# Attention masks by a minimum on VectorE behind the exponential, values three units behind the scores

## The chip, the cores and the metric

The program runs on all eight cores of one Trainium2 chip, one batch element a core, with no exchange between them. The time is the device time of the slowest core in microseconds. Each core has TensorE (matrix products into PSUM), ScalarE (activation functions), VectorE and GpSimd (elementwise work; GpSimd's queue POOL also issues the weight loads), and SyncE, whose queue SP issues the other DMAs.

## The reference, cut to what matters

Two layers, each with token mixing, cross-attention and a gated feed-forward block, on a sequence of 2048 with 1024 channels. Token mixing has three parts side by side: a convolution module (256 channels, 31 taps, layer norm, silu), a gated linear recurrence (256 channels, `h[t] = a[t] h[t-1] + b[t]`, a scan along the sequence) and windowed attention (8 heads of 64) in three patterns: dilation 1 with windows of 128, dilation 4 with 512, dilation 16 with 2048.

```
rel = qi - ki + n
mask = (rel >= 0) & (rel <= n) & (blk_start + ki - n >= 0)
s = jnp.where(mask[None, :, None, None], s, -jnp.inf)
p = jnp.exp(s - m);  o = (p / den) @ v
o = sum over patterns of softmax(lse) * o
```

A query sees its own block up to itself and the block before from its own position on. Both kernels leave out the maximum: they sum exp(s) v and exp(s) over all three patterns in one accumulation and divide once.

## The kernel before

Keys lie on the 128 partitions and queries along the columns, so scores come out transposed. A unit is up to 512 score columns for each of the two heads of a pair, in two PSUM banks. There are four head pairs p, and 20 units a pair (`UNITS`, line 612): first four of the pattern with dilation 16, then for each quarter m of the sequence two of dilation 1 and two of dilation 4; 80 units a layer. `unit_parts` gives the key and query slices of a unit. Nearly every 128 x 128 part is a triangle, lower (same block) or upper (block before), so each pattern has one row of masks, `MSK[:, pat, :]`.

`pe_mix` (line 720) issues, for t from 0 to 84: the scores of unit t, the values of unit t-2, and the work beside them (`pe_beside`: convolution taps, recurrence gates, layer-norm sums). `pe_scores` first multiplies the identity by the mask row into both banks (line 665), which puts 0 or -2^20 there, and adds the scores on top (line 671). `act_mix` (line 764) takes exp(0.125 s) of the unit into bfloat16 (`PP`, a ring of four, or `P2` for dilation 16; line 774). `pe_values` multiplies by the values and by 64 columns of ones (lines 690, 703), so that the denominators come out of the same product; the whole output of a quarter collects in banks 4 and 5, which `LAST` marks: units 7, 11, 15 and 19 of each pair end a quarter. Its first unit also adds the four units of dilation 16 (32 small matmuls, line 690).

`dve_mix` (line 904) evicts a finished quarter to `OS` at step `LAST`+2 (line 913), which frees the banks; `act_den` makes the reciprocal of the sums by Ln and Exp at `LAST`+3 (lines 785 to 789); VectorE divides into `QT` at `LAST`+4 (line 921). Behind them in the same step stands `dve_beside` (line 936): four tap operations (lines 975, 980) in steps 0 to 3 of a period of 18 steps, and for the period before it, in its steps 18, 19 and 20, a product (988), centring (942) with a product (992) and the scan (995), and the gate's product (1002). The scans are thus in steps 19, 37, 55 and 73. GpSimd has a few products and casts in `pool_mix`.

Every engine works strictly in this written order; semaphores tie them. The scores of unit t need the exponential of unit t-2 (two pairs of score banks), and a quarter's first values need the eviction of the quarter before. SP loads the values back in block order (`VR`, five slots). POOL loads `IDENT`, `EYE` and `MSK` during the projection, and the next weights after the last division of the layer (line 1250).

Of the kernel before, what the change touches and what calls it, by code (L numbers as in the profile page):

```python
# [9 lines left out]
ALU = mybir.AluOpType  # L10
# [9 lines left out]
HT = 1024  # L20
EPS = 1e-6
NCORES = 8

PC = {}
_o = 0
for _n, _w in [("g_mix_pre", 8), ("g_mix_post", 8), ("g_mem_pre", 8), ("g_mem_kv", 8), ("g_mem_post", 8),
# [7 lines left out]

SEMAPHORES = ["setup_sp", "setup_pool", "masks", "xin0", "xin1", "xin2", "xin3", "xin4", "sqv", "xst0", "xst1", "xre0", "xre1", "consts", "full", "sq", "rs", "h", "x",
              "y", "ynorm", "ws0", "ws1", "ws2", "ws3", "wv", "gw", "csn0", "csn1", "ones_v", "rope", "rot", "mv0", "mv1", "mv2", "mv3", "xf0", "xf1", "xf2", "vs", "vd0", "vd1",
              "vr0", "vr1", "vr2", "vr3", "vr4", "pexp", "o_out", "rinv", "attn", "diag", "glu_s", "glu", "conv", "ln", "silu",
              "bx", "bg", "lam", "lamv", "u", "ub", "gate", "decay", "beta", "a2", "sqp", "lru", "memx", "memn", "km", "vm", "pm",
              "den", "pn", "am", "bm", "wk0", "wk1", "wq0", "wq1", "wo", "ug", "halo", "tap", "gelu", "fix", "g", "wd0", "wd1", "wd2", "out"]

# [123 lines left out]
def program(nc, bk, wts, dr, sb, psum):  # L164
# [381 lines left out]
    def pool_project(pool, l):  # L546
        if l:
            for w in bk.due("pool", ("full", ("y", l - 1, "ffn_post", 1, 7))):
                pool.wait_ge(*w)
        pool_feed(pool, wts.index[("in", l, 0, 4)] + 3)  # L550
        pool.dma_start(out=WV.rearrange("p k (a c) -> p k a c", a=4), in_=dr["w_in"][l, 16:20].rearrange("a p k c -> p k a c")).then_inc(
            *bk.hit("wv", ("wv", l), by=16))
        pool.dma_start(out=IDENT, in_=dr["ident"][:, 0:128]).then_inc(*bk.hit("setup_pool", ("ident", l), by=16))
        pool.dma_start(out=EYE, in_=dr["ident"][:, 128:160]).then_inc(*bk.hit("setup_pool", ("ident", l), by=16))
        for a in range(4):
            pool.dma_start(out=GW[:, a, :], in_=dr["gw"][l, a]).then_inc(*bk.hit("gw", ("gw", l), by=16))
        pool.memset(VS.rearrange("p s a c -> p (s a c)"), 1.0).then_inc(*bk.hit("ones_v", ("ones_v", l)))
        pool_feed(pool, wts.index[("in", l, 1, 4)])
        for w in bk.due("pool", ("sq_used", (l, "mix_pre", 1), 7, 1)):
            pool.wait_ge(*w)  # L560
        pool.dma_start(out=MSK.rearrange("p a t -> p (a t)"), in_=dr["msk"]).then_inc(*bk.hit("masks", ("masks", l), by=16))
        pool_feed(pool, wts.index[("in", l, 1, 1)] + 4)
        pool_mix(pool, l)
# [88 lines left out]
    def rows(hh):  # L652
        return slice(64 * hh, 64 * hh + 64)

    def pe_scores(pe, l, t):
        u = UNITS[t]
        p, pat = u[0], u[1]
        tile = ("score", l, t)
        b, emptied = bk.open_tile(tile, 2, at=2 * (t % 2))
        for w in bk.due("pe", *emptied, ("ident", l), ("masks", l), *[("moved", l, h, 4 * (p // 2) + i) for h in range(2) for i in range(4)]):  # L660
            pe.wait_ge(*w)
        wd = unit_width(u)
        parts = unit_parts(u)
        for hh in range(2):
            pe.matmul(ps[b + hh][:, 0:wd], IDENT, MSK[:, pat, 0:wd], start=True, stop=False)  # L665
        c = 0
        for j, (keys, queries) in enumerate(parts):
            nq = len(range(S)[queries])
            c += nq
            for hh in range(2):  # L670
                mm = pe.matmul(ps[b + hh][:, c - nq:c], KT[rows(hh), p, keys], QT[rows(hh), p, queries], start=False,  # L671
                               stop=j == len(parts) - 1)
        mm.then_inc(*bk.hit("full", ("full", tile)))

    def v_block(p, pat, n, hh):
# [2 lines left out]
    def pe_values(pe, l, t):  # L678
        u = UNITS[t]
        p, pat, m, i = u  # L680
        if pat == 2:
            return
        tile = ("o", l, p, m)
        if pat == 0 and i == 0:
            b, emptied = bk.open_tile(tile, 2, at=4)
            for w in bk.due("pe", *emptied, ("v_in", l, p, 2), *[("pexp", l, v) for v in range(20 * p, 20 * p + 4)]):
                pe.wait_ge(*w)
            for r in range(16):
                for hh in range(2):
                    mm = pe.matmul(ps[4 + hh][:, r:TB:16], v_block(p, 2, r, hh), P2[:, r // 4, hh, 128 * (r % 4) + 32 * m:128 * (r % 4) + 32 * m + 32],  # L690
                                   start=r == 0, stop=False)
            if m == 3:
                mm.then_inc(*bk.hit("full", ("p2_used", l, p), ("v_used", l, p, 2)))
        for w in bk.due("pe", ("v_in", l, p, pat), ("pexp", l, t)):
            pe.wait_ge(*w)
        src, _ = p_tile(l, u)
        parts = values_of(u)
        c = 0
        for j, (n, cols) in enumerate(parts):
            nq = len(range(TB)[cols])  # L700
            c += nq
            for hh in range(2):
                mm = pe.matmul(ps[4 + hh][:, cols], v_block(p, pat, n, hh), src[:, hh, c - nq:c], start=False,  # L703
                               stop=t in LAST and j == len(parts) - 1)
        mm.then_inc(*bk.hit("full", ("pv_done", l, u), *([("full", tile)] if t in LAST else []),
                            *([("v_used", l, p, pat)] if m == 3 and i == 1 else [])))
# [11 lines left out]
                pe_ln(pe, l, tb, "norm")  # L718

    def pe_mix(pe, l):  # L720
        for t in range(NU + 5):
            if t < NU:
                pe_scores(pe, l, t)
            if 2 <= t < NU + 2:
                pe_values(pe, l, t - 2)
            pe_beside(pe, l, t)

    def pe_conv(pe, l, tb, ch, part):
# [34 lines left out]

    def act_mix(act, l):
        act_lambda(act, l)
        for t in range(NU + 5):
            if t < NU:
                u = UNITS[t]
                wd = unit_width(u)
                tile = ("score", l, t)  # L770
                dst, before = p_tile(l, u)
                for w in bk.due("act", ("full", tile), *before):
                    act.wait_ge(*w)
                act.activation(out=dst[:, :, 0:wd], in_=pair(bk.bank(tile)).rearrange("p (a t) -> p a t", a=2)[:, :, 0:wd], func=AF.Exp,  # L774
                               scale=0.125).then_inc(*bk.hit("pexp", ("pexp", l, t), ("emptied", tile)))
            if t - 3 in LAST:
                act_den(act, l, *LAST[t - 3])
            act_beside(act, l, t)

    def act_den(act, l, p, m):  # L780
# [97 lines left out]

    def pool_mix(pool, l):

        for t in range(NU + 5):
            for tb in range(NTB):
                k = t - PERIOD * tb
                if k == 5:
# [18 lines left out]

    def dve_mix(dve, l):
        dve_lambda(dve, l)
        for t in range(NU + 5):
            if t - 2 in LAST:
                p, m = LAST[t - 2]
                n = 4 * p + m
                tile = ("o", l, p, m)  # L910
                for w in bk.due("dve", ("full", tile), *([("rinv", l, (n - 2) // 4, (n - 2) % 4)] if n >= 2 else [])):
                    dve.wait_ge(*w)
                dve.tensor_copy(out=OS[:, n % 2, :, :].rearrange("p a t -> p (a t)"), in_=pair(4)).then_inc(
                    *bk.hit("o_out", ("o_out", l, p, m), ("emptied", tile)))
            if t - 4 in LAST:
                p, m = LAST[t - 4]
                n = 4 * p + m
                for w in bk.due("dve", ("rinv", l, p, m), ("o_out", l, p, m)):
                    dve.wait_ge(*w)
                for hh in range(2):  # L920
                    ins = dve.tensor_tensor(out=QT[rows(hh), p, tbs(m)], in0=OS[rows(hh), n % 2, hh, :], in1=R2[rows(hh), n % 2, :], op=ALU.mult)
                ins.then_inc(*bk.hit("attn", ("attn", l, p, m)))
            dve_beside(dve, l, t)

    def dve_lambda(dve, l):

# [782 lines left out]
def _host_tables():  # L1709
    inv = (1.0 / (np.float32(10000.0) ** (np.arange(0, 64, 2, dtype=np.float32) / np.float32(64)))).astype(np.float32)  # L1710
    ang = (np.arange(S, dtype=np.float32)[:, None] * inv[None, :]).astype(np.float32)
    cos = np.cos(ang).astype(np.float32)
    sin = np.sin(ang).astype(np.float32)
    d = np.arange(128) % 32
    cosT = np.ascontiguousarray(cos[:, d].T)
    sinT = np.ascontiguousarray(sin[:, d].T)
    k = np.arange(128)[:, None]
    q = np.arange(128)[None, :]
    m_same = np.where(q >= k, 0.0, -2.0 ** 20).astype(np.float32)
    m_next = np.where(q <= k, 0.0, -2.0 ** 20).astype(np.float32)  # L1720
    msk = np.concatenate([m_same, m_next, m_same, m_next, m_same, m_same, m_next, m_next, m_same, m_same, m_same, m_same], axis=1)
    return cosT, sinT, np.ascontiguousarray(msk)
def _prep_shared(inp):
# [62 lines left out]
```

## Time and profile before

| | us |
|---|---|
| median of the runs (2346.78 to 2347.66) | 2347.22 |
| the profiled execution, its time | 2338.47 |
| its span on the slowest core (the eight: 2317.3 to 2336.6) | 2336.6 |
| TensorE busy | 2104.2 (90%) |
| VectorE busy | 1218.7 (52%) |
| ScalarE busy | 1201.3 (51%) |
| GpSimd busy | 492.0 (21%) |
| mask matmuls, line 665, 320 of them | 99.2 |
| exponentials, line 774, 160 of them (PP 120.1, 128 records; P 32 records) | 1.0 each |

The span is from the first to the last instruction of the slowest core. Busy times of TensorE overlap, as matmuls are pipelined: the distance from one start to the next says more than a duration. A group's idle time is that of the engine just before the instruction, with what released it. The granted clock is that of TensorE, 1.00 being 2.4 GHz and 0.50 being 1.2 GHz; its mean over the span is 0.959 on this core. Layer 0's mix lies at 213 to 440 us, layer 1's at 1353 to 1577.

### The profile page before, as it was taken

How to read it: one execution, taken by the hardware profiler on the slowest of the kernel's cores; microseconds unless marked ns; L12 is line 12 of the kernel's file. 1: busy time of each engine (PE TensorE's matmuls, PEld its weight loads, DVE VectorE, ACT ScalarE, POOL GpSimd, SP SyncE). 2: the span in 40 equal slices, each digit the busy share in tenths (PEclk: the TensorE clock that was granted, in tenths of full speed). 3: DMA queues.
4: the chain of work that ended last, by engine and by line, in shares of the span. 5: the costliest groups of instructions: out<-in, count | busy, mean ns of one | idle time of the engine just before them, and what ended most of it. 6: DMA issues, size and time to landing. Idle time of an engine off the chain costs nothing.

```text
span 2336.6 us, 32741 instructions; the slowest of 8 cores (2317.3 to 2336.6 us)
## 1 busy us (share of the span) xinstructions
PE 2104.2 (90%) x11760; PEld 976.4 (42%) x11760; DVE 1218.7 (52%) x1169; ACT 1201.3 (51%) x1621; POOL 492.0 (21%) x528
## 2 busy tenths in 40 slices
PE   4988897799989999999997998789999899999995
PEld 1433443455434444444443444444544344444442
DVE  2444454337338870787155525543626597249813
ACT  1312786677555641666123167785766556245521
POOL 1100111111004540344110011111100245125520
PEclk9989898899999999999998999889999999999998
DMA  9656220854004554456566642136610256535743
GB/s 215 117 99 149 83 67 14 206 83 76 16 4 67 87 80 62 88 105 115 81 112 146 122 123 77 45 141 118 100 28 1 41 74 94 73 59 108 118 60 98
DMA packets 147293, 207.50 MB, mean 89 GB/s; under 512 B 59584, under 2 KB 82368, under 8 KB 147136
## 3 DMA queue, kind: packets, MB, share of 16 engines
q0 software_dynamic: 67360, 114.40, 33.5%
q1 hardware_dynamic: 79776, 91.00, 12.8%
q8 instruction: 99, 1.62, 0.3%
q14 instruction: 58, 0.48, 0.1%
HBM read 279.41 MB, written 23.07 MB: 129 GB/s over the span
## 4 chain that ended last, share of the span: by engine, by line
PE 59%; ACT 11%; SPq 8%; DVE 8%; issue 7%; DMA 5%; POOL 1%; DVEq 0%; ACTq 0%; POOLq 0%
PE psum L333 21%; PE psum L1300 13%; SPq L593 5%; PE psum L1149 5%; PE psum L1124 5%; PE psum L322 3%; SPq L1031 2%; PE psum L703 2%; PE psum L665 2%; PE psum L671 2%; PE psum L205 1%; DMA WS<-w_out 1%; PE psum L217 1%; ACT PP L774 1%; DVE HA L284 1%
## 5 line engine op out<-in xcount | busy, mean ns | idle before, releaser
L333 PE MATMUL psum<-HB,WS 128*128 128x512 bf16 x1408 | 309.1, 380 | 12.1 <-DMA WS<-w_up 5.9
L333 PE MATMUL psum<-HA,WS 128*128 128x512 bf16 x1408 | 310.8, 382 | 7.9 <-ACT RS L229 6.0
L1300 PE MATMUL psum<-G,WD 128*128 128x512 bf16 x1408 | 308.5, 379 | 0.0
L372 ACT ACTIVATE SQY<-psum 128x1024 bf16<-128x1024 f32 x96 | 98.3, 1024 | 350.9 <-PE psum L1300 250.4
L1398 POOL TENSOR_TENSOR G<-GT,UU 128x1024 bf16<-128x1024 f32 x88 | 216.7, 2463 | 203.2 <-ACT GT L1332 129.4
L1353 DVE SCALAR_TENSOR_TENSOR GT<-psum,PAR,GT 128x1023 f32<-128x1023 f32 x88 | 112.5, 1279 | 240.1 <-ACT GT L1322 239.7
L333 PEld LDWEIGHTS psum<-HB,WS 128*128 128x128 bf16 x1408 | 136.7, 98 | 181.5 <-issue 19.9
L333 PEld LDWEIGHTS psum<-HA,WS 128*128 128x128 bf16 x1408 | 137.6, 98 | 176.9 <-issue 15.4
L1300 PEld LDWEIGHTS psum<-G,WD 128*128 128x128 bf16 x1408 | 137.8, 98 | 166.1
L351 POOL DMA_DIRECT2D WS<-w_up x176 | 98.3, 559 | 413.1 <-PE psum L333 351.3
L537 DVE TENSOR_TENSOR RT<-psum,CSN 128x512 f32<-128x512 f32 x128 | 81.2, 684 | 172.4 <-PE psum L322 172.3
L322 PE MATMUL psum<-HA,WS 128*128 128x512 bf16 x512 | 126.4, 404 | 20.9 <-ACT RS L229 10.9
L774 ACT ACTIVATE PP<-psum 128x1024 bf16<-128x1024 f32 (+2 forms) x128 | 120.1, 950 | 48.3 <-PE psum L671 47.1
L322 PE MATMUL psum<-HB,WS 128*128 128x512 bf16 x512 | 123.8, 399 | 20.7 <-DVE HB L284 14.3
L1353 DVE SCALAR_TENSOR_TENSOR UU<-psum,PAR,UU 128x1023 f32<-128x1023 f32 x88 | 112.5, 1279 | 37.3 <-ACT UU L1322 37.0
L665 PE MATMUL psum<-MSK,IDENT 128*128 128x512 bf16 (+2 forms) x320 | 99.2, 394 | 31.4 <-ACT PP L774 19.8
L1149 PE MATMUL psum<-PM,BM 128*128 128x512 bf16 x512 | 117.8, 385 | 0.9 <-ACT HB L375 0.9
L1357 DVE SCALAR_TENSOR_TENSOR UU<-psum,PAR,UU 128x1022 f32<-128x1022 f32 x88 | 112.8, 1282 | 9.5 <-DVE UU L1353 0.5
L1357 DVE SCALAR_TENSOR_TENSOR GT<-psum,PAR,GT 128x1022 f32<-128x1022 f32 x88 | 112.8, 1282 | 9.5 <-DVE GT L1353 0.5
L441 ACT CAST VS<-psum 128x512 bf16<-128x512 f32 x32 | 18.8, 586 | 191.6 <-DMA vd<-VS 106.1
L703 PE MATMUL psum<-PP,VR 128*128 128x128 bf16 (+1 forms) x816 | 105.1, 292 | 7.6 <-DMA VR<-vd 7.6
L1322 ACT ACTIVATE UU<-psum,PAR 128x1024 f32<-128x1024 f32 (+1 forms) x88 | 106.4, 1209 | 0.0
(159 smaller groups left out, 3146.8 us busy)
## 6 DMA issues: line engine op xcount, KB each, us to landing
WS<-w_up POOLq DMA_DIRECT2D x176, 256.0 KB, 4.3
WD<-w_dn POOLq DMA_DIRECT2D x64, 352.0 KB, 4.6
VR<-vd SPq DMA_DIRECT2D x24, 768.0 KB, 5.8
WS<-w_in POOLq DMA_DIRECT2D x64, 256.0 KB, 5.2
XA<-xT SPq DMA_DIRECT2D x16, 512.0 KB, 9.7
XB<-xT SPq DMA_DIRECT2D x16, 512.0 KB, 14.0
WS<-w_out POOLq DMA_DIRECT2D x32, 256.0 KB, 4.7
WK<-w_mkv POOLq DMA_DIRECT2D x8, 1024.0 KB, 15.1
```

What stands on the lines that cost most here:

```text
L322: mm = pe.matmul(ps[b], WS[:, s, kc, :], rhs(kc), start=kc == 0, stop=kc == 7)
L333: mm = pe.matmul(ps[b + tq], WS[:, s, kc, :], rhs(kc, tq), start=kc == 0, stop=kc == 7)
L593: sp.dma_start(out=(QT, KT)[qk][at:at + 32, 2 * g + hd // 2, tbs(2 * h + tq)], in_=STG[h][32 * hd:32 * hd + 32, slot, ab, :]).then_inc(*bk ...
L665: pe.matmul(ps[b + hh][:, 0:wd], IDENT, MSK[:, pat, 0:wd], start=True, stop=False)
L703: mm = pe.matmul(ps[4 + hh][:, cols], v_block(p, pat, n, hh), src[:, hh, c - nq:c], start=False, stop=t in LAST and j == len(parts) - 1)
L774: act.activation(out=dst[:, :, 0:wd], in_=pair(bk.bank(tile)).rearrange("p (a t) -> p a t", a=2)[:, :, 0:wd], func=AF.Exp, scale=0.125).th ...
L1124: mm = pe.matmul(ps[b + tq], AM[:, dc, at:at + 128], HH[h][:, dc, tbs(tq)], start=dc == 0, stop=dc == 7)
L1149: mm = pe.matmul(ps[b + tq], BM[:, kc, 128 * oc:128 * oc + 128], PM[:, kc, tbs(tq)], start=kc == 0, stop=kc == 7)
L1300: mm = pe.matmul(ps[b + tq], WD[:, n % 3, i, :], G[:, gc, tbs(tq)], start=gc == 0, stop=gc == NGC - 1)
L1353: dve.scalar_tensor_tensor(out=out[:, 1:HT], in0=psum[:, b * TB:b * TB + HT - 1], scalar=par(l, "ffn_conv_w", 3 * cc + 1), in1=out[:, 1:HT ...
L1357: dve.scalar_tensor_tensor(out=out[:, 2:HT], in0=psum[:, b * TB:b * TB + HT - 2], scalar=par(l, "ffn_conv_w", 3 * cc), in1=out[:, 2:HT], o ...
L1398: pool.tensor_tensor(out=G[:, gc, :], in0=conv_buf(gc, 0), in1=conv_buf(gc, 1), op=ALU.mult).then_inc(*bk.hit("g", ("g", l, h, gc)))
```

## The change

The mask matmuls and the identity's load go. The mask tile now holds 0 where a score is masked and the largest bfloat16 elsewhere, and VectorE takes the minimum with it behind the exponential, in place, one instruction a unit for both heads (`dve_mask`), the mask row being read twice by a stride of 0. Values wait for that instead of the exponential and come three units behind the scores instead of two; eviction, denominators and division each move one step further behind.

```
+BIG = float(np.uint32(0x7F7F0000).view(np.float32))
-        pool.dma_start(out=IDENT, in_=dr["ident"][:, 0:128]).then_inc(*bk.hit("setup_pool", ("ident", l), by=16))
...
+    LAG = 3
     def pe_scores(pe, l, t):
...
-        for w in bk.due("pe", *emptied, ("ident", l), ("masks", l), *[("moved", l, h, 4 * (p // 2) + i) for h in range(2) for i in range(4)]):
+        for w in bk.due("pe", *emptied, *[("moved", l, h, 4 * (p // 2) + i) for h in range(2) for i in range(4)]):
             pe.wait_ge(*w)
-        for hh in range(2):
-            pe.matmul(ps[b + hh][:, 0:wd], IDENT, MSK[:, pat, 0:wd], start=True, stop=False)
...
-                mm = pe.matmul(ps[b + hh][:, c - nq:c], KT[rows(hh), p, keys], QT[rows(hh), p, queries], start=False,
-                               stop=j == len(parts) - 1)
+                mm = pe.matmul(ps[b + hh][:, c - nq:c], KT[rows(hh), p, keys], QT[rows(hh), p, queries], start=True,
+                               stop=True)
...
     def pe_values(pe, l, t):
-            for w in bk.due("pe", *emptied, ("v_in", l, p, 2), *[("pexp", l, v) for v in range(20 * p, 20 * p + 4)]):
+            for w in bk.due("pe", *emptied, ("v_in", l, p, 2), *[("pmask", l, v) for v in range(20 * p, 20 * p + 4)]):
...
-        for w in bk.due("pe", ("v_in", l, p, pat), ("pexp", l, t)):
+        for w in bk.due("pe", ("v_in", l, p, pat), ("pmask", l, t)):
...
     def pe_mix(pe, l):
-        for t in range(NU + 5):
+        for t in range(NU + 6):
             if t < NU:
                 pe_scores(pe, l, t)
-            if 2 <= t < NU + 2:
-                pe_values(pe, l, t - 2)
+            if LAG <= t < NU + LAG:
+                pe_values(pe, l, t - LAG)
...
     def act_mix(act, l):
-            if t - 3 in LAST:
-                act_den(act, l, *LAST[t - 3])
+            if t - LAG - 1 in LAST:
+                act_den(act, l, *LAST[t - LAG - 1])
...
     def dve_mix(dve, l):
-            if t - 2 in LAST:
-                p, m = LAST[t - 2]
+            if 1 <= t <= NU:
+                dve_mask(dve, l, t - 1)
+            if t - LAG in LAST:
+                p, m = LAST[t - LAG]
...
-            if t - 4 in LAST:
-                p, m = LAST[t - 4]
+            if t - LAG - 2 in LAST:
+                p, m = LAST[t - LAG - 2]
...
+    def dve_mask(dve, l, t):
+        u = UNITS[t]
+        wd = unit_width(u)
+        tile, _ = p_tile(l, u)
+        for w in bk.due("dve", ("pexp", l, t), ("masks", l)):
+            dve.wait_ge(*w)
+        dve.tensor_tensor(out=tile[:, :, 0:wd], in0=tile[:, :, 0:wd], in1=MSK[:, u[1], 0:wd].unsqueeze(1).to_broadcast([128, 2, wd]),
+                          op=ALU.min).then_inc(*bk.hit("pmask", ("pmask", l, t)))
...
-    m_same = np.where(q >= k, 0.0, -2.0 ** 20).astype(np.float32)
-    m_next = np.where(q <= k, 0.0, -2.0 ** 20).astype(np.float32)
+    m_same = np.where(q >= k, BIG, 0.0).astype(np.float32)
+    m_next = np.where(q <= k, BIG, 0.0).astype(np.float32)
```

## Rows read from the trace of the kernel before

**Rows 1.** Busy by stretch: window, length, PE, PEld, DVE, ACT, POOL; granted clock; DMA.

```profile
236.00:252.00 16.00, 15.96 (x165) 7.99 (x162) 3.83 (x4) 11.04 (x14) 0.61 (x1) 0.93 0.22 56
284.00:312.00 28.00, 27.19 (x308) 15.03 (x308) 10.45 (x14) 26.68 (x37) 3.54 (x3) 0.90 0.12 32
340.00:368.00 28.00, 25.20 (x276) 13.51 (x276) 10.39 (x13) 25.46 (x31) 4.16 (x4) 0.99 0.03 8
398.00:410.00 12.00, 11.89 (x119) 5.51 (x120) 2.01 (x2) 8.94 (x12) 0.25 (x1) 0.83 0.01 1
1353.00:1577.00 224.00, 188.15 (x1907) 98.52 (x1906) 106.15 (x116) 166.25 (x210) 30.36 (x25) 0.89 0.30 94
```

**Rows 2.** Timeline, TensorE in one unit: start us, us, engine, line, operation.

```profile
255.72 0.61 PE L665 MATMUL psum<-MSK,IDENT 128*128 128x512 bf16 x2
256.26 0.40 PE L671 MATMUL psum<-QT,KT 64*128 64x256 bf16 x6
```

**Rows 3.** Groups of instructions, VectorE, whole span: busy us, mean ns, idle before.

```profile
L1239 DVE TENSOR_TENSOR PM<-PM,DN 128x1024 bf16<-128x1024 bf16 x32 | 37.7, 1221 | 36.0 <-ACT DN L1223 36.0
...
L948 DVE TENSOR_TENSOR AC<-AC,RS 128x512 f32<-128x512 f32 x16 | 10.4, 692 | 11.3 <-ACT RS L820 11.2
...
L988 DVE TENSOR_TENSOR T<-T,U 128x1024 f32<-128x1024 f32 x8 | 9.8, 1225 | 10.3 <-ACT T L866 10.3
...
L975 DVE TENSOR_SCALAR U<-BX,PAR 128x1024 f32<-128x1024 f32 x8 | 6.5, 814 | 10.5 <-DMA KT<-STG 9.9
```

**Rows 4.** Timeline around the first scan: unit 17's exponential, VectorE, then those behind it.

```profile
262.84 1.01 ACT L774 ACTIVATE PP<-psum 128x1024 bf16<-128x1024 f32 x1
...
269.13 1.39 DVE L921 TENSOR_TENSOR QT<-OS,R 64x512 bf16<-64x512 f32 x2 [3.88 <-ACT R L789]
270.55 1.29 DVE L942 SCALAR_TENSOR_TENSOR AC<-psum,AC 128x512 f32<-128x512 f32 x2
271.76 1.75 DVE L992 TENSOR_TENSOR T<-T,T 128x1024 f32<-128x1024 f32 x1
273.61 2.94 DVE L995 TENSOR_TENSOR_SCAN T<-T,T 128x1024 f32<-128x1024 f32 x1
276.48 1.25 DVE L980 SCALAR_TENSOR_TENSOR U<-BX,PAR,U 128x1024 f32<-128x1024 f32 x1
...
277.72 1.21 DVE L1002 TENSOR_TENSOR BG<-T,BG 128x1024 bf16<-128x1024 f32 x1
...
280.05 1.21 DVE L913 COPY OS<-psum 128x1024 f32<-128x1024 f32 x1
...
281.41 0.63 ACT L785 ACTIVATE R<-OS 64x512 f32<-64x512 f32 x1 [4.29 <-DVE OS L913]
...
284.45 1.01 PE L665 MATMUL psum<-MSK,IDENT 128*128 128x512 bf16 x2 [4.60 <-ACT P L774]
```

**Rows 5.** Timeline at the start of the mix.

```profile
232.67 0.80 PE L703 MATMUL psum<-PP,VR 128*128 128x256 bf16 x4 [4.81 <-DMA VR<-vd]
...
238.01 1.02 ACT L774 ACTIVATE PP<-psum 128x1024 bf16<-128x1024 f32 x1 [2.42 <-PE psum L671]
```

**Rows 6.** Timeline around the second scan: eviction, openings of a quarter, unit 43.

```profile
315.78 1.22 DVE L913 COPY OS<-psum 128x1024 f32<-128x1024 f32 x1 [0.74 <-PE psum L703]
...
317.98 1.11 PE L690 MATMUL psum<-P,VR 128*128 128x32 bf16 x32
...
332.82 1.00 ACT L774 ACTIVATE P<-psum 128x1024 bf16<-128x1024 f32 x1
...
337.56 1.89 PE L690 MATMUL psum<-P,VR 128*128 128x32 bf16 x32
```

**Rows 7.** Timeline, TensorE behind the third scan.

```profile
377.10 1.86 PE L690 MATMUL psum<-P,VR 128*128 128x32 bf16 x32 [8.11 <-DVE OS L913]
```

**Rows 8.** Timeline before the fourth scan, and the end of the mix.

```profile
421.12 1.22 DVE L913 COPY OS<-psum 128x1024 f32<-128x1024 f32 x1 [2.51 <-PE psum L703]
...
440.23 0.59 PE L333 MATMUL psum<-CA,WS 128*128 128x512 bf16 x2 [1.48 <-DVE OS L913]
```

More of the change, by code:

```diff
@@ L36 @@
               "y", "ynorm", "ws0", "ws1", "ws2", "ws3", "wv", "gw", "csn0", "csn1", "ones_v", "rope", "rot", "mv0", "mv1", "mv2", "mv3", "xf0", "xf1", "xf2", "vs", "vd0", "vd1",
-              "vr0", "vr1", "vr2", "vr3", "vr4", "pexp", "o_out", "rinv", "attn", "diag", "glu_s", "glu", "conv", "ln", "silu",
+              "vr0", "vr1", "vr2", "vr3", "vr4", "pexp", "pmask", "o_out", "rinv", "attn", "diag", "glu_s", "glu", "conv", "ln", "silu",
               "bx", "bg", "lam", "lamv", "u", "ub", "gate", "decay", "beta", "a2", "sqp", "lru", "memx", "memn", "km", "vm", "pm",
@@ L659, in pe_scores @@
         b, emptied = bk.open_tile(tile, 2, at=2 * (t % 2))
-        for w in bk.due("pe", *emptied, ("ident", l), ("masks", l), *[("moved", l, h, 4 * (p // 2) + i) for h in range(2) for i in range(4)]):
+        for w in bk.due("pe", *emptied, *[("moved", l, h, 4 * (p // 2) + i) for h in range(2) for i in range(4)]):
             pe.wait_ge(*w)
-        wd = unit_width(u)
         parts = unit_parts(u)
-        for hh in range(2):
-            pe.matmul(ps[b + hh][:, 0:wd], IDENT, MSK[:, pat, 0:wd], start=True, stop=False)
         c = 0
@@ L765, in act_mix @@
         act_lambda(act, l)
-        for t in range(NU + 5):
+        for t in range(NU + 6):
             if t < NU:
@@ L879, in pool_mix @@
     def pool_mix(pool, l):
-        for t in range(NU + 5):
+        for t in range(NU + 6):
             for tb in range(NTB):
@@ L905, in dve_mix @@
         dve_lambda(dve, l)
-        for t in range(NU + 5):
-            if t - 2 in LAST:
-                p, m = LAST[t - 2]
+        for t in range(NU + 6):
+            if 1 <= t <= NU:
+                dve_mask(dve, l, t - 1)
+            if t - LAG in LAST:
+                p, m = LAST[t - LAG]
                 n = 4 * p + m
```

## The prediction

> **What bounds the kernel now.** I read the busy times by stretch first [rows 1]. The change touches only the token mixing, which in each of the two layers is 80 units over about 225 us. TensorE looks full there: 15.96 of 16 us, 27.19 of 28. But ScalarE is nearly full in the same stretches, 26.68 of 28 us and 25.46 of 28. TensorE's own timeline then shows what a unit pays for its mask: the two mask matmuls start at 255.72 and the scores at 256.26 [rows 2], so 0.54 us a unit; there are 160 units. If TensorE set the pace everywhere, 160 x 0.54 = 86 us would go. It does not. Three engines take turns, and the timelines of ScalarE and VectorE tell where.
>
> ScalarE's idle time in a stretch is the most that a faster TensorE can give back there. It is 16 - 11.04 = 5.0 us in 236 to 252, 28 - 26.68 = 1.3 in 284 to 312, 28 - 25.46 = 2.5 in 340 to 368 and 12 - 8.94 = 3.1 in 398 to 410 [rows 1].
>
> Four times a layer VectorE sets the pace instead. Around the scan it runs without a gap [rows 4]: division by the sum 1.39, centring 1.29, multiply 1.75, scan 2.94, tap 1.25, gate product 1.21, a second tap, and only then the eviction of the attention output at 280.05. ScalarE waits 4.29 us for that eviction, and TensorE, which needs ScalarE's next exponential, waits 4.60. What matters is therefore where masks and evictions stand in VectorE's order.
>
> **The change part by part.**
>
> *Mask matmuls gone.* 0.54 us a unit off TensorE, and about twice that at the lower clock. It counts only where ScalarE idles. At the start of the mix TensorE waits for a DMA until 232.67 [rows 5], and everything before is hidden by it. Behind it one unit of scores has already been issued, because values now come three units behind, and the mask matmuls of the units 8 to 14 fall away; ScalarE's first wait of 2.42 us at 238.01 [rows 5] mostly goes. I take 4.5 of the 5.0 us. In the other three stretches I take 0.8 of 1.3, 1.5 of 2.5 and 2.5 of 3.1. Gains a layer: 9.3 us.
>
> *160 minimum instructions on VectorE.* No row shows one with all three operands in two bytes. The nearest in form is the product into PM, 1.221 us for 1024 columns with a float32 factor; the nearest in bytes is 512 float32 columns at 0.692, three operands of 2048 bytes a partition, exactly what 1024 bfloat16 columns are. VectorE can pass two elements a cycle where form allows: a one-source operation takes 0.814 for 1024 float32 columns, a two-source one 1.225 [rows 3]. I take 0.69, and 1.22 as the other end. The Trainium skill (VectorE: DVE Perf Modes, The perf-mode tier table) says that a tensor_tensor with only 16-bit operands in SBUF passes two elements a cycle; with the page's fixed part this is about 0.69 us as an estimate, so by the page the sum keeps the low end, and by the nearest form it would be the high one. 80 masks are then 55 us a layer (98 at the high end). Outside the scan windows VectorE is idle over half the time: 10.45 us busy of 28, 10.39 of 28 [rows 1]. The masks are covered there, values having a unit more of slack. Inside the windows nothing covers them.
>
> *Order around the scan.* VectorE's mask of unit t-1 is first in step t; the eviction moves from two steps behind a group's last unit to three, the division from four to five. The scan stands in steps 19, 37, 55 and 73. I count each window from the exponential that opens it.
>
> Window 1 (steps 18 to 22). Before, the dense run began with a division that had waited for ScalarE and ended with the eviction at 281.26. After, from the exponential of unit 17 [rows 4], which ends at 263.85: mask, eviction 1.2, two operations 2.0, mask, centring 1.2, multiply 1.8, scan 2.9, tap 1.2, mask, division 1.4, gate product 1.2, tap 1.2, mask, tap 1.2, mask, eviction: 283.7, 2.4 later. ScalarE has done one exponential more by then (1.0 us). Net +1.6.
>
> Window 2 (steps 36 to 42) is the expensive one. Before, the eviction of the group that ends with unit 35 is in step 37, in front of the scan: 315.78, and TensorE opens the next group at 317.98 without a stall [rows 6]. After, it is in step 38, behind the scan. The values of unit 36 need those two banks. So: mask, division, two operations, mask, centring, multiply, scan, tap, mask, eviction, ended at 326.7. TensorE stops, after the scores of unit 39, from about 319.5 until then, more than 7 us, and restarts at the lower clock (a group's opening matmuls took 1.89 us there against 1.11 [rows 6]). From 326.7: values 2.5, taps 0.6, scores 1.1 (strided reads), exponential of unit 40 at 330.9; three more units of 2.7 us give the exponential of unit 43 at 338.6 where it was at 332.82 [rows 6], +5.8. It was behind a denominator of 1.9 us that now still stands after it: +7.7.
>
> Window 3 (steps 54 to 59). Here the eviction was behind the scan before too, and TensorE stood 8.11 us for it until 377.10 [rows 7]. After, five masks more in the run put it at 380.7, but scores of a further unit have been issued meanwhile; unit 60's exponential comes when it did (385). Net 0.
>
> Window 4 (steps 72 to 79) has no taps. The eviction at 421.12 [rows 8] was in front of the scan and moves behind it, to about 429.7, as in window 2; the remaining units follow, and the last group gets a mask in series with it (0.7). Against the first output-projection matmul at 440.23 [rows 8] I get about 443.2: +3.0. The weights for cross-attention and for the later projection tiles are queued on POOL behind the last division, so nothing later absorbs it.
>
> *The rest.* Two loads of the identity leave POOL's queue far ahead of the mix: 0. The first mask waits for the mask tile, loaded over 90 us before: 0. The taps of the first steps are now queued behind masks, and their result is not wanted until step 5: 0. Storage for values and exponentials is handed back one unit later, which TensorE's own order already guarantees before the next scores: 0.
>
> **Sum.** A layer: -9.3 + 1.6 + 7.7 + 0 + 3.0 = +3.0. Layer 1's mix has the same run of work and times (224 us, ScalarE 166.25 busy [rows 1]), so +6.0 for both. The profiled execution took 2338.5 us for a span of 2336.6; with the change 2344.5. The median of the runs shown is 8.7 above the profiled one, which gives 2353 us.
>
> **The rivals.**
>
> *A. VectorE runs the minimum at one element a cycle (slower).* Each mask is 1.22 instead of 0.69. Priced where masks stand in a dense run ahead of an eviction: 5, 3, 5 and 3 in the four windows and the last one of the mix, 17 x 0.53 = 9 us a layer, 18 in all: 2371. For it: the product into PM and a mask row read twice from one copy. Against: the byte count above. It decides when the mask takes over about 0.9 us. With GpSimd's products beside it even more: the multiply in front of the scan took 1.75 us against 1.225 for the same form elsewhere [rows 3, 4].
>
> *B. The evictions pushed behind the scan cost nothing (faster).* If ScalarE has enough of its own to do meanwhile, windows 2 and 4 cost 0 and 0.5. A layer: -9.3 + 1.6 + 0.5 = -7.2, 2347.2 - 14.4 = 2333. For it: before, TensorE was the slow one in window 2, so what masks cost there comes back. Against: ScalarE's denominators wait for the same evictions.
>
> *C. TensorE is the bound throughout.* -86 us: 2261. Against it stands ScalarE's 26.68 of 28 us.
>
> *D. TensorE, less busy, is granted the lower clock more often.* The stretch 398 to 410 had 0.83, 340 to 368 had 0.99 [rows 1]. Where ScalarE sets the pace, TensorE's work falls by 43 of some 188 us a layer; each extra fall would cost the difference of the rows at either clock, 0.8 us for a group's opening, some 1.5 us a fall; two falls a layer are 6 us: 2359. The Trainium skill (TensorE: Matmul & The Clock Gate, What's actually happening) has the throttled state as the default that activity releases, which speaks for this rival; the stretches with ScalarE at the limit and the clock at 0.99 speak against.
>
> **How the numbers follow.** My forecast 50%, A 20%, B 17%, D 10%, C 3%. Predicted 2353. The forecast's own range is 2344 to 2362, from the shares taken of the idle times and about 3 us on window 2. The range runs from B's 2333 to A's 2371 with 3 us for contention: 2333 to 2374; outside are half of B, C and a dearer A. Two per cent are 47 us, about what tells a change from none here. Faster by that only with C: 0.03. Slower only if A comes with contention and more stalls at the scans: 0.04. Same: 0.93.
>
> **What would show it.** The minimum's mean time, 0.69 or 1.22. In the second and fourth windows a wait of TensorE of some 7 us for the eviction, absent before, with a granted clock near half behind it; in the first a wait of ScalarE for the eviction ending some 2.5 us later than before relative to unit 17. ScalarE over 90% busy in the stretch behind the first DMA. The first output-projection matmul some 3 us later after the mix began. I would be wrong if VectorE were held up elsewhere by the wait for each exponential (its queue is strictly in order, so a late exponential now holds evictions too), or if the idle times of ScalarE are made of short waits for gates rather than for scores.

## The result, and the profile after

The changed kernel took 2365.62 us in the median of 11 runs, against 2344.4 for the kernel before, measured beside it. The ratio is 1.0085, 95% interval 1.0065 to 1.0106: slower by about 20 us, which is outside the measurement's uncertainty and well inside two per cent. Four of the 11 runs, in which the cores of one die or of both were granted a lower clock, are over 2% longer; they count in the median and not in the ratio. Its profiled execution took 2359.51 us with a span of 2357.9 on the slowest core, against 2338.47 and 2336.6 before. The forecast was 2353, with 2344 to 2362 as its own range and 2333 to 2374 as the range with the rivals.

Busy times by stretch of the changed kernel come first, with the columns of [rows 1]. Line numbers from here on are those of the kernel shown, so the exponential of line 774 is at 773 in the changed one.

```profile
236.00:252.00 16.00, 14.34 (x196) 9.01 (x194) 8.57 (x12) 13.76 (x18) 0.61 (x1) 0.91 0.30 79
284.00:312.00 28.00, 21.40 (x277) 14.35 (x276) 16.43 (x24) 27.10 (x37) 3.94 (x3) 0.89 0.12 31
312.00:340.00 28.00, 19.85 (x159) 11.23 (x160) 22.60 (x24) 11.98 (x16) 4.93 (x3) 0.54 0.28 80
340.00:368.00 28.00, 17.25 (x207) 10.40 (x211) 13.44 (x19) 24.49 (x33) 4.17 (x3) 0.74 0.10 25
398.00:410.00 12.00, 7.91 (x88) 3.97 (x86) 8.52 (x13) 10.39 (x16) 1.03 (x1) 0.72 0.01 1
```

The kernel before had this in the second scan's stretch:

```profile
312.00:340.00 28.00, 23.14 (x235) 12.06 (x234) 20.34 (x21) 22.27 (x29) 4.29 (x4) 0.95 0.39 109
```

TensorE no longer looks full anywhere: 17.25 of 28 us where it had 25.20 [rows 1]. ScalarE did not fill up in its place: in 340 to 368 it has 24.49 us where it had 25.46. And in 312 to 340, the second scan's window, ScalarE works 11.98 of 28 us where it had 22.27, and TensorE's granted clock is 0.54 where it had 0.95. The freed time is there, but the other engines do not use it.

The minimum is one group for each tile. These are the groups of VectorE between 205 and 450 us, busy and mean ns as in [rows 3].

```profile
L932 DVE TENSOR_TENSOR PP<-PP,MSK 128x1024 bf16<-128x1024 bf16 x52 | 39.5, 763 | 37.0 <-ACT PP L773 36.6
L932 DVE TENSOR_TENSOR P<-P,MSK 128x1024 bf16<-128x1024 bf16 x16 | 10.8, 684 | 4.3 <-ACT P L773 4.3
```

0.684 us is the value taken (0.69), so rival A falls. The other group's 0.763 is a mean over two kinds of instruction, told apart at the end.

**The second scan** is where most of the loss is. The timeline of the changed kernel, VectorE first, then TensorE, then ScalarE:

```profile
313.47 0.69 DVE L932 TENSOR_TENSOR PP<-PP,MSK 128x1024 bf16<-128x1024 bf16 x1
314.07 1.28 DVE L952 SCALAR_TENSOR_TENSOR AC<-psum,AC 128x512 f32<-128x512 f32 x2
315.27 1.81 DVE L1002 TENSOR_TENSOR T<-T,T 128x1024 f32<-128x1024 f32 x1
317.19 2.94 DVE L1005 TENSOR_TENSOR_SCAN T<-T,CST,T 128x1024 f32<-128x1024 f32 x1
320.06 1.25 DVE L990 SCALAR_TENSOR_TENSOR U<-BX,PAR,U 128x1024 f32<-128x1024 f32 x1
321.23 0.68 DVE L932 TENSOR_TENSOR PP<-PP,MSK 128x1024 bf16<-128x1024 bf16 x1
321.83 1.21 DVE L914 COPY OS<-psum 128x1024 f32<-128x1024 f32 x1
...
315.69 0.64 PE L670 MATMUL psum<-QT,KT 64*128 64x128 bf16 x8
323.19 1.87 PE L689 MATMUL psum<-P,VR 128*128 128x32 bf16 x32 [6.87 <-DVE OS L914]
...
316.42 1.02 ACT L773 ACTIVATE PP<-psum 128x1024 bf16<-128x1024 f32 x1 [1.60 <-PE psum L670]
323.19 0.63 ACT L784 ACTIVATE R<-OS 64x512 f32<-64x512 f32 x1 [5.75 <-DVE OS L914]
```

VectorE runs without a gap through the scan to the eviction, which stands behind a minimum. TensorE waits 6.87 us for it and opens the next quarter in 1.87 us, where it took 1.11 without a stall before [rows 6]; ScalarE waits 5.75 us for the same copy.

To see every stretch at once I split each layer's mix at the starts of the exponentials of fixed units, and took the mean over the eight cores and the two layers. "Slot" is such a stretch. The kernels without masks and the hybrid are experiments of the next section.

| slot (units), us | before | no masks, two behind | no masks, three behind | after | hybrid |
|---|---|---|---|---|---|
| 0 to 17 | 42.8 | 41.4 | 39.0 | 39.6 | 40.0 |
| 17 to 24, scan 1 | 22.7 | 22.7 | 19.6 | 24.0 | 19.9 |
| 24 to 36 | 30.2 | 29.5 | 29.5 | 29.5 | 29.5 |
| 36 to 44, scan 2 | 20.3 | 20.2 | 28.4 | 29.6 | 24.0 |
| 44 to 54 | 25.9 | 24.2 | 26.6 | 26.6 | 26.2 |
| 54 to 64, scan 3 | 36.3 | 34.3 | 29.6 | 34.5 | 30.4 |
| 64 to 72 | 22.5 | 21.8 | 21.5 | 21.6 | 21.6 |
| 72 to the projection, scan 4 | 19.6 | 18.5 | 20.6 | 22.3 | 19.1 |
| the mix | 220.3 | 212.6 | 214.8 | 227.7 | 210.6 |
| projection to its weights | 19.9 | 20.0 | 23.9 | 24.1 | 22.6 |

The last row runs from the first output-projection matmul to where TensorE goes on after its longest wait for that projection's weights. The mix is 7.4 us longer a layer and the stretch behind it 4.1, together 23 us for both layers; the mean span grew by 22.3.

### The profile page after: what moved, and what is told of

Read it like the earlier page. It is cut to its first block, busy times and chain, and to the rows that moved or that the text cites. A ratio compares the mean times of both kernels' runs of the same rounds, so it can differ in the third digit from the quotient of the medians.

```text
span 2357.9 us, 32392 instructions; the slowest of 8 cores (2341.2 to 2357.9 us)
## 1 busy us (share of the span) xinstructions
PE 2039.9 (87%) x11251; PEld 976.1 (41%) x11440; DVE 1320.6 (56%) x1329; ACT 1198.1 (51%) x1621; POOL 502.6 (21%) x526
## 4 chain that ended last, share of the span: by engine, by line
PE 57%; ACT 12%; DVE 10%; issue 8%; SPq 6%; DMA 6%; POOL 1%; DVEq 0%; ACTq 0%; POOLq 0%
PE psum L334 21%; PE psum L1310 13%; PE psum L1159 5%; PE psum L1134 4%; PE psum L323 4%; SPq L593 3%; SPq L1041 2%; ACT PP L773 2%; PE psum L702 2%; DMA WS<-w_out 2%; PE psum L670 1%; PE psum L206 1%; PE psum L218 1%; PE psum L427 1%; DVE HA L285 1%
## 5 line engine op out<-in xcount | busy, mean ns | idle before, releaser
L334 PE MATMUL psum<-HA,WS 128*128 128x512 bf16 x1380 | 307.6, 380 | 9.4 <-ACT RS L230 6.0
L670 PE MATMUL psum<-QT,KT 64*128 64x128 bf16 (+1 forms) x1072 | 103.8, 316 | 57.7 <-ACT PP L773 52.1
L323 PE MATMUL psum<-HA,WS 128*128 128x512 bf16 x502 | 123.5, 400 | 26.4 <-ACT RS L230 13.9
L323 PE MATMUL psum<-HB,WS 128*128 128x512 bf16 x501 | 122.7, 398 | 21.8 <-DVE HB L285 14.1
L932 DVE TENSOR_TENSOR PP<-PP,MSK 128x1024 bf16<-128x1024 bf16 (+2 forms) x128 | 88.9, 707 | 82.1 <-ACT PP L773 81.1
L702 PE MATMUL psum<-PP,VR 128*128 128x128 bf16 (+1 forms) x816 | 119.3, 321 | 15.4 <-DVE PP L932 12.4
```

The source lines that it names most:

```text
L323: mm = pe.matmul(ps[b], WS[:, s, kc, :], rhs(kc), start=kc == 0, stop=kc == 7)
L334: mm = pe.matmul(ps[b + tq], WS[:, s, kc, :], rhs(kc, tq), start=kc == 0, stop=kc == 7)
```

## The experiments

Ratios are to the kernel before, run beside each. "LAG" is the number of units by which values follow the scores.

**Values three behind alone.** The kernel before, with the new order of values, evictions, denominators and divisions, and mask matmuls as they were.

```
+    LAG = 3
-            if 2 <= t < NU + 2:
-                pe_values(pe, l, t - 2)
+            if LAG <= t < NU + LAG:
+                pe_values(pe, l, t - LAG)
```

> The kernel before with one thing changed: values three units behind the scores, evictions, denominators and divisions each one step later. Mask matmuls stay, no minimum. Theory of the order (evictions moved behind the scans and behind the layer norm's last work are what costs): units 36 to 44 take 7 us longer a layer than the 20.2 before, the mix and what follows it 10 us a layer, in all 2362 to 2368. Theory of the load (VectorE's 80 minimums a layer cost): nothing changes, 2342 to 2348. Theory of the clock (TensorE without its mask matmuls is granted less): nothing changes either, clock 0.95 to 0.96.

Measured: 1.0082 (1.0050 to 1.0113), within the intervals as much as the whole change (its mean span grew by 16.9 us against 22.3). The mix is 4.7 us longer a layer, with the loss in the second scan (20.3 to 29.8) and gains in the first (22.7 to 19.9) and third (36.3 to 31.5); behind the mix 4.2 more are lost. Its clock is 0.96, no lower than before. So the order alone can cost that much, without a minimum and without a fallen clock.

**The minimum with values two behind.**

```
-    LAG = 3
+    LAG = 2
```

> The changed kernel with values two units behind the scores again (evictions back in their old steps), minimum kept. Order: units 36 to 44 fall from 29.6 us to about 23, the end of the mix to what it was: 2340 to 2348 in all. Load: the same minimums stand in the same dense runs and values wait for them with less slack: 2364 or more. Clock: as the changed kernel, 2364.

Measured: 1.0057 (1.0037 to 1.0076). The second scan falls from 29.6 to 26.8, not to 20: the eviction is ahead of the scan again, but TensorE now waits for the minimum of the unit behind it. The fourth grows from 22.3 to 25.0, as one unit less of scores is ahead of the values. The 23 us and the 2340 to 2348 that the theory of the order gave were missed: the order is not the whole cause either.

**No masks at all, three behind and two behind.** Masking is left out, neither matmuls nor minimum; this bounds what each of the two costs.

```
-            if 1 <= t <= NU:
-                dve_mask(dve, l, t - 1)
-        for w in bk.due("pe", ("v_in", l, p, pat), ("pmask", l, t)):
+        for w in bk.due("pe", ("v_in", l, p, pat), ("pexp", l, t)):
```

> The changed kernel with no minimum at all: the causal masking is left out, values wait for the exponential. Values stay three units behind. Load: the whole loss goes and TensorE's gain stays, 2325 to 2332; units 36 to 44 at 21 us. Order: units 36 to 44 still 26 to 28 us, total 2345 to 2352. Clock: it stays as low as in the changed kernel, 0.93, and units 44 to 54 stay at 26.5 us.

> The kernel before with the mask matmuls left out and nothing in their place (causal masking left out), values two units behind: what TensorE's freed time is worth alone. By ScalarE's idle times as I took them, 9.3 us a layer: 2324 to 2330. If TensorE set the pace throughout, 86 us: 2257. If the lower clock eats it: 2340.

Measured: 1.0002 (0.9983 to 1.0021) at three, 0.9938 (0.9920 to 0.9955) at two. Without any minimum the second scan already takes 28.4 of its 29.6 us at three behind, near the 26 to 28 of the theory of the order, and TensorE's mean granted clock is 0.94 there. With the table this splits the change into three terms a layer. Freed TensorE, order untouched: 220.3 to 212.6, -7.7. One unit more of lag: +2.2, made of -2.4, -3.1 and -4.7 (start, scans 1 and 3) and +8.2, +2.4 and +2.1 (scan 2, the slot behind it, scan 4), with 3.9 more behind the mix. The minimum: +12.9, of which 4.4, 1.2, 4.9 and 1.7 in the four scans. This split holds for the order in which the terms are taken. At two behind the minimum adds 19.0 us to the mix (212.6 to 231.6), so once the minimum is there the longer lag shortens the mix by 3.9 us, where without masks it lengthens it by 2.2. Masks of 0.69 us are thus not free where VectorE sets the pace, and the gain from 160 mask matmul pairs is about 15 us, not 86: rival C falls.

**The minimum, with the identity matmuls kept as idle work** (they write the banks, and the scores overwrite them).

```
+        for hh in range(2):
+            pe.matmul(ps[b + hh][:, 0:wd], IDENT, MSK[:, pat, 0:wd], start=True, stop=True)
```

> The changed kernel with the mask matmuls kept as idle work: they write the banks, the scores write over them, so TensorE has its old load and the minimum does the masking. Clock: the granted clock returns to 0.95 to 0.96, units 44 to 54 fall back from 26.6 to 26, and the total is 2362 or less although TensorE has 86 us more work. Order and load: the clock is worth nothing, TensorE's 3 to 5 us a layer of gain are lost: 2370 to 2376.

Measured: 1.0187 (1.0165 to 1.0209), clock 0.955. TensorE's clock is back near its 0.959, and the kernel is a further 1.0% slower, more than the 2370 to 2376 us expected. A clock kept up by matmuls with no use is worth less than the matmuls cost. A fallen clock is also not needed for the loss, since the order alone had as large a ratio at 0.96. What the fall costs by itself is not shown: this kernel raises the clock and loads TensorE at once.

**Evictions earlier.** The evictions of units 35 and 71 are moved from behind the scan to just ahead of it; a second kernel moves that of unit 79, the layer's last, too, from behind layer norm's last work (lines 964, 969) to ahead of it.

```
+    EARLY = (35, 71)          # the second kernel: (35, 71, 79)
+            if t + 1 - LAG in EARLY:
+                dve_evict(dve, l, t + 1 - LAG)
             dve_beside(dve, l, t)
```

> The changed kernel with the evictions of units 35 and 71 put in front of the scans of their neighbouring steps (steps 37 and 73), where they were before the change; nothing else moves. Order: units 36 to 44 fall from 29.6 us to 24 or 25 a layer (what is left is the minimum of unit 37 behind the scan, for which its values wait), the end of the mix by 1 us: 2348 to 2354 in all. If the minimums behind the scan alone set that window, as 26.8 us in the kernel with values two behind suggests: 27 us and 2357.

> As the one before, and the eviction of unit 79 too is put in front of the layer norm's last work (step 81). If the later division of the last quarter is what delays the weights behind the mix, the stretch from the first output-projection matmul to the restart after the weights' wait falls from 24.3 us to 20 to 21 in layer 0 and the total by 3 to 6 us against the one before. If not, no difference beyond 2 us.

Measured: 1.0071 (1.0046 to 1.0095) and 1.0031 (1.0016 to 1.0046). The first got little: the second scan 29.6 to 27.9 us, not the 24 or 25 of the theory of the order but near the 27 of its rival, the minimums behind the scan. TensorE's timeline of the first kernel shows why:

```profile
320.18 1.87 PE L690 MATMUL psum<-P,VR 128*128 128x32 bf16 x32 [0.36 <-DVE OS L929]
327.93 1.01 PE L703 MATMUL psum<-PP,VR 128*128 128x256 bf16 x6 [3.84 <-DVE PP L938]
```

The wait for the eviction went from 6.87 to 0.36 us, and 3.84 us of waiting for a minimum came in its place: the next unit's mask still stands behind the scan. Two things were queued behind the scan that TensorE wanted, and taking away one exposes the other. The second kernel gains 0.4% more. Here is the end of layer 0's mix, VectorE and then TensorE, in the changed kernel and in the second one:

```profile
451.46 0.55 DVE L964 TENSOR_SCALAR AC<-AC,PAR 128x512 f32<-128x512 f32 x1 [1.70 <-ACT RS L833]
451.92 1.29 DVE L969 TENSOR_TENSOR CA<-AC,RS 128x512 bf16<-128x512 f32 x2
453.13 1.22 DVE L914 COPY OS<-psum 128x1024 f32<-128x1024 f32 x1
456.65 1.39 DVE L922 TENSOR_TENSOR QT<-OS,R 64x512 bf16<-64x512 f32 x2 [2.31 <-ACT R L788]
...
473.51 1.01 PE L334 MATMUL psum<-CA,WS 128*128 128x512 bf16 x2 [5.97 <-DMA WS<-w_out]
```

```profile
443.45 1.23 DVE L929 COPY OS<-psum 128x1024 f32<-128x1024 f32 x1
...
448.51 1.39 DVE L917 TENSOR_TENSOR QT<-OS,R 64x512 bf16<-64x512 f32 x2 [0.27 <-ACT R L789]
...
467.43 1.01 PE L334 MATMUL psum<-CA,WS 128*128 128x512 bf16 x2 [8.98 <-DMA WS<-w_out]
```

The last eviction is now ahead of layer norm's work, and with it the last division and the weight loads that POOL holds back until then; TensorE goes on at 467.43 instead of 473.51. The two cores had begun their mixes at different times, so the means over the cores say more: from the first projection matmul to the weights it is 24.3 us in layer 0 for the changed kernel, 24.8 for the first and 21.6 for the second; in layer 1 23.8, 23.7 and 21.7. Of the 10 us by which the second kernel's mean span is shorter than the first's, 5.2 lie there; the rest is spread over stretches that the edit leaves alone.

**Matmul masks, three behind, all three evictions early.**

> Mask matmuls as before the change, no minimum, values three units behind, and the evictions of units 35, 71 and 79 early. Order: the lag keeps what it gave in the first and third windows (19.9 us for units 17 to 24 against 22.7, 19.1 for units 54 to 60 against 23.5) and the second window returns to 20 to 22 us: 7 us a layer off, 2326 to 2334, faster than both kernels. If the lag itself costs (units 44 to 54 took 27.9 us with it against 25.9): 2338 to 2345.

Measured: 1.0002 (0.9978 to 1.0025). The 2326 to 2334 us hoped for were missed, and what was expected if the lag itself costs came instead. The mix is 216.5 us against 220.3. With mask matmuls the lag shortens three of the scans' slots (17 to 24: 19.9; 54 to 64: 31.7; 72 to the projection: 19.2), but the second scan stays at 23.8 against 20.3, units 44 to 54 at 27.7 against 25.9, and 22.3 against 19.9 us pass behind the mix. With the evictions in place the lag breaks even.

**The mask chosen by the unit.** That points to a version: the mask on TensorE around the scans, where VectorE is late, and on VectorE elsewhere. It keeps both mask tiles; values three behind with the early evictions, or values two behind with the old ones.

```
+    BYPE = [t for t in range(NU) if (16 <= t < 24 or 35 <= t < 44 or 52 <= t < 60 or t >= 70) and unit_width(UNITS[t]) == TB]
+        if t in BYPE:
+            for hh in range(2):
+                pe.matmul(ps[b + hh], IDENT, one, start=True, stop=False)
-            if 1 <= t <= NU:
+            if 1 <= t <= NU and t - 1 not in BYPE:
                 dve_mask(dve, l, t - 1)
```

> Values three behind and the three evictions early, as in evict_early_all, but the mask is chosen by the unit: units 16 to 23, 35 to 43, 52 to 59 and 70 to 79 (full width ones) get mask matmuls again, the others the minimum. Theory (a mask belongs to the engine that is not late there): each stretch takes what the better of the earlier kernels showed. Start to unit 17 39.6 us (after: 40.3), 17 to 24 19.9 (the matmul kernels at three behind), 24 to 36 29.6, 36 to 44 23.7 (matmul_lag3_early 23.6 to 24.0, against 27.5 with the minimum), 44 to 54 26.7, 54 to 60 19.0, 60 to 72 34.1, 72 to 79 14.9: 212 us for the mix of a layer against 220.3 before, then 2.2 behind the mix given back, so -6 us a layer, -12 in all: ratio 0.995. Rival (the time gained outside the windows is only a shift in when the engines meet, since VectorE's windows end where VectorE's own chain of work ends): the stretches ahead of the scans gain and the scans' windows grow by as much: ratio 1.000, as matmul_lag3_early. If the minimum outside the windows is what costs, 24 to 36 and 44 to 54 stay at or above 31.0 and 27.6.

> The same choice of the mask by the unit, with values two behind and the evictions where they were before. Theory: the windows stay as before (17 to 24 22.7, 36 to 44 20.2, 54 to 60 23.5, 72 to 79 16.0), the stretches between gain what two-behind with the minimum showed (8 to 17 22.9, 44 to 54 25.8, 60 to 72 33.9; 24 to 36 30.3), so 218 us for the mix of a layer against 220.3 before: -2.5 us a layer, ratio 0.998. Rival (with only two behind, a minimum between exponential and values is in series and delays TensorE in the stretches too): the mix stays at 220 or above, ratio 1.000 or more.

Measured: 0.9920 (0.9889 to 0.9952), 2326.9 us, and 0.9965 (0.9945 to 0.9986), 2336.4 us. Both beat the kernel before, and the first the changed one too, by 1.6% as the two ratios go (0.9920 / 1.0085). Its mix is 210.6 us against the 212 expected, and every slot came within 1 us of what was expected from the earlier kernels; its mean span is 11 us shorter than before, where 12 were expected. Behind the mix 2.7 us are lost, where 2.2 were allowed for. The rival (the gain only moves the point where the engines meet) falls. For the second the expected 218 was 216.7. The stretches of the first, TensorE opening the quarter at the second scan (line 700 there) and a row of busy times:

```profile
313.72 1.09 PE L700 MATMUL psum<-P,VR 128*128 128x32 bf16 x32
...
340.00:368.00 28.00, 24.08 (x277) 13.55 (x276) 18.60 (x20) 24.75 (x29) 5.70 (x4) 1.00 0.01 2
```

No wait stands beside the opening, it takes 1.09 us instead of 1.87, and the clock in 340 to 368 is 1.00 where the changed kernel had 0.74.

## Why the prediction was right, and where its steps were not

The sign of the sum was right, and so was the mechanism of the largest loss within the mix, the eviction behind the second scan. The size was not: +6 us forecast against some +20 measured. The measured 2365.62 lies above the forecast's own 2344 to 2362 and inside the wider range only in the part that reached up to rival A, a minimum of 1.22 us, which is false. That the wide range held is therefore partly luck. Two sums also slip: in window 1 2.4 less 1.0 is 1.4, not 1.6, and in window 2 three units of 2.7 us behind 330.9 give 339.0, not 338.6. Per layer, in the prediction's order:

- **The minimum's duration** (0.69 taken): 0.684. Right, from the row nearest in bytes rather than in form. The Trainium skill (VectorE: DVE Perf Modes, The perf-mode tier table) gave the same low end as an estimate, and the trace agrees with 0.684.
- **The start, -4.5:** -3.2 for units 0 to 17. The idle time of ScalarE was a bound, and I took too large a share: even with no masks and the same order only 1.4 us go. The longer lag gives 2.4 more, and the minimum takes 0.6. ScalarE was to be over 90% busy behind the first DMA and is at 13.76 of 16 us, 86%.
- **284 to 312, -0.8:** -0.7 for units 24 to 36. Right.
- **340 to 368, -1.5:** +0.7 for units 44 to 54. Wrong in sign. The freed TensorE does give -1.7 at two behind, but the lag takes 2.4 back. In the changed kernel TensorE waits 2.77 us there for ScalarE, opens the quarter at the lower clock, and then ScalarE waits:

```profile
347.84 0.41 PE L670 MATMUL psum<-QT,KT 64*128 64x128 bf16 x4 [2.77 <-ACT PP L773]
348.50 1.87 PE L689 MATMUL psum<-P,VR 128*128 128x32 bf16 x32 [0.25 <-issue]
...
351.49 0.41 PE L761 MATMUL psum<-UB,GW 128*128 128x512 bf16 x1
...
351.99 0.69 ACT L851 ACTIVATE T<-psum,CST 128x512 f32<-128x512 f32 x1 [2.74 <-PE psum L761]
```

  I priced this stretch by ScalarE's idle time and put nothing for the longer lag. That the loss is a pile left by the second scan is not borne out: early evictions shorten the second scan to 27.9 us or, with mask matmuls, to 23.8, and units 44 to 54 stay at 26.6 and 27.7, where they had 26.6 and 27.9 without them. Why three behind costs this stretch 2.4 us even with no minimum was not tested.
- **398 to 410, -2.5:** -0.9 for units 64 to 72. Same mistake as at the start: idle time was taken as gain, and with no masks at all only 0.7 to 1.0 us go.
- **Window 1, +1.6:** +1.3. Right: the lag saves 3.1 and the masks in the dense run cost 4.4. ScalarE's wait for the eviction ends 20.8 us behind the start of unit 17's exponential, 2.2 more than before, where some 2.5 were forecast. The run ended with the eviction, as said:

```profile
275.42 0.68 DVE L932 TENSOR_TENSOR P<-P,MSK 128x1024 bf16<-128x1024 bf16 x1
276.02 1.27 DVE L990 SCALAR_TENSOR_TENSOR U<-BX,PAR,U 128x1024 f32<-128x1024 f32 x1
277.22 0.68 DVE L932 TENSOR_TENSOR P<-P,MSK 128x1024 bf16<-128x1024 bf16 x1
277.82 1.21 DVE L914 COPY OS<-psum 128x1024 f32<-128x1024 f32 x1
...
279.18 0.63 ACT L784 ACTIVATE R<-OS 64x512 f32<-64x512 f32 x1 [3.00 <-DVE OS L914]
```

- **Window 2, +7.7:** +9.4. The mechanism is shown by the 6.87 us wait, where "more than 7 us" was forecast. The step priced the eviction as the only thing behind the scan that TensorE waits for; the early evictions show that a minimum behind the scan is a second lock on the same door.
- **Window 3, 0:** -1.8 for units 54 to 64. The lag saves 4.7 there, masks cost 4.9, and the matmuls that are gone were worth 2.0.
- **Window 4 to the projection, +3.0:** +2.7. Right, with a wait of TensorE for the eviction of 5.45 us, where some 7 were forecast:

```profile
435.01 1.87 PE L689 MATMUL psum<-P,VR 128*128 128x32 bf16 x32 [5.45 <-DVE OS L914]
```

- **"Nothing later absorbs it":** true, and too little said. I did not follow the layer's last eviction, which passed from ahead of layer norm's last work to behind it; the last division follows it, and weight loads hang on that. The stretch behind the mix grew by 4.1 us in each layer (20.2 to 24.3 and 19.7 to 23.8), sized at 0: the largest single miss. The path shows in the means over the cores: the last division ends 9.9 us behind the first projection matmul where it ended 5.4 behind it, and TensorE goes on 13.9 to 14.8 us after that division in both kernels. With unit 79's eviction early the division ends 6.7 us behind the matmul, and the stretch is 21.6 in layer 0 and 21.7 in layer 1. The division is then still 1.3 us later than before, which is most of the 1.5 and 1.9 us that are left. In the kernels with mask matmuls at the end and the eviction early, TensorE goes on only 15.2 to 16.4 us after the division; that was not explained.

The gains were forecast at 9.3 us a layer and the four slots give 4.1 (with window 3 5.9); the windows at +12.3 against 13.4 (1.3, 9.4, 2.7), and behind the mix stand 4.1 against 0. The first output-projection matmul comes 7.4 us later after the mix began, where some 3 were forecast. So the two steps that missed most are the shares taken of ScalarE's idle times and the end of the layer. Of the rivals, B (evictions pushed behind the scan cost nothing) falls with the 6.87 us wait, A with 0.684 us and C with the kernels without masks. D has part of the truth: the mean clock fell from 0.959 to about 0.93, and the opening at the second scan took 1.87 instead of 1.11 us, though the kernel before had openings of 1.89 and 1.86 too [rows 6, 7]. The kernel that kept the clock was slower and the lag alone had as large a ratio at 0.96, so D is not the main cause; its own share is open.

The time from layer 0's restart to layer 1's mix is 1.5 us shorter and that from layer 1's restart to the end 0.4 longer, in work that is the same in both kernels. They were not explained.

## What to carry to other kernels

Before moving work from a full engine to an idle one, ask when the receiving engine is late, not how idle it is on average: VectorE was free half the time and the masks cost 12.9 us a layer all the same with values three behind, nearly all of it in four windows. When a lag in a software pipeline grows by a step, list for every instruction that moves what it now stands behind in its own queue, the last one of the loop included. And an operation that two engines can do need not be given to one of them: chosen unit by unit it beat both.

## What the runs showed of the hardware

Four minimums in layer 0's mix took 1.57 or 1.81 us instead of 0.69, each time beside the same product on GpSimd. The changed kernel's timeline, GpSimd and VectorE, two of the four:

```profile
254.99 2.12 POOL L895 TENSOR_TENSOR T<-T 128x1024 f32<-128x1024 f32 x1 [17.79 <-ACT T L869]
255.85 1.81 DVE L932 TENSOR_TENSOR PP<-PP,MSK 128x1024 bf16<-128x1024 bf16 x1 [0.49 <-ACT PP L773]
...
303.36 1.89 POOL L895 TENSOR_TENSOR T<-T 128x1024 f32<-128x1024 f32 x1 [12.53 <-ACT T L869]
304.23 1.57 DVE L932 TENSOR_TENSOR PP<-PP,MSK 128x1024 bf16<-128x1024 bf16 x1
```

The products end at 257.11 and 305.25, the minimums at 257.66 and 305.80: both 0.55 us behind the product, a little less than a minimum takes alone. That is how it looks when the minimum starts its work only when the product is done. The excess, 0.9 to 1.1 us four times, spread over 52 instructions is 0.08, which is what lifts the group's mean from 0.684 to 0.763. The Trainium skill (SBUF — State Buffer, Summary: rules for kernel authors) says that when a VectorE instruction with two inputs in SBUF runs beside a GpSimd instruction that reads there, the one that comes second is blocked until the other is done; by that rule the wait is the rest of the product, and the trace agrees with its 0.55 us. GpSimd was held up too: its cast of the tap sums (`UB<-U`) took 3.10 us from 228.14 on, with five minimums on VectorE, and 1.30 us from 277.49 on, with one.
